# Modulation matrix cut into quarters of shift and scale columns, three of them multiplied between the first projection products

### What is the reference?

```python
c_act = jax.nn.silu(c)
ada = c_act @ w_ada[l] + b_ada[l]                  # 1024 -> 3 * 1024
shift, scale, gate = jnp.split(ada, 3, axis=-1)
h = rms_norm(x) * (1.0 + scale[:, None, :]) + shift[:, None, :]
p = h @ w_in[l]                                    # 1024 tokens, 1024 -> D_IN
(qa, ka, va, lra, ga, ...) = split_columns(p)
log_alpha = jax.nn.log_sigmoid(lra @ w_gla_gate2[l] + b_gla_gate[l]) / GLA_GATE_TAU
```

### Which lines change?

Each of four pieces of the modulation matrix now holds 256 shift columns and the 256 scale columns that belong to them, so that one piece serves two blocks of hT. The first projection chunk is loaded in two halves, the first with a semaphore of its own, and it stands in the queue behind the first modulation piece and ahead of the other three. TensorE multiplies only piece 0 before the projection; pieces 1, 2 and 3 come in the projection's blocks 1, 3 and 5. The order on ScalarE and VectorE follows.

```diff
-    for c in range(6):
+    for c in range(4, 6):
         table[f"ada{c}"] = KB, 512, [(0, "w_ada", 0, c * 512, 512)]
+    for g in range(4):
+        table[f"modulation{g}"] = KB, 512, [(0, "w_ada", 0, g * 256, 256), (256, "w_ada", 0, D + g * 256, 256)]
...
-        sp.dma_start(v, laid).then_inc(self.landed[i], 16)
+        if n == 0:
+            sp.dma_start(v[:, 0:KB // 2, :], laid[:, 0:KB // 2, :]).then_inc(self.first_half_landed, 16)
+            sp.dma_start(v[:, KB // 2:KB, :], laid[:, KB // 2:KB, :]).then_inc(self.landed[i], 16)
+        else:
+            sp.dma_start(v, laid).then_inc(self.landed[i], 16)
...
-            ada_load(0)
-            sp.dma_start(ada[1][:, 0:4, :], k.laid["ada2"][:, 0:4, :]).then_inc(ada_in[1], 16)
-            sp.dma_start(ada[1][:, 4:8, :], k.laid["ada2"][:, 4:8, :]).then_inc(ada1_rest_in, 16)
+            sp.dma_start(ada[0][:, 0:4, :], k.laid["modulation0"][:, 0:4, :]).then_inc(ada_in[0], 16)
+            sp.dma_start(ada[0][:, 4:8, :], k.laid["modulation0"][:, 4:8, :]).then_inc(ada0_rest_in, 16)
             k.w.load_up_to(sp, k.c_qka)
+            ada_load(1)
             ada_load(2)
             ada_load(3)
...
             rows_stored(0)
-            rows_stored(1)
-            for b in range(4):
+            for b in (0, 1):
+                rounded(b)
                 split[k.c_qka].split_act(act, blocks=(b,))
-                rounded(b)
-            split[k.c_qka].split_act(act, blocks=range(4, KB))
-            rows_stored(2)
-            rows_stored(3)
-            for b in range(4, KB):
-                rounded(b)
+            split[k.c_qka].split_act(act, blocks=(2, 3))
+            for c in (1, 2, 3):
+                rows_stored(c)
+                rounded(2 * c)
+                rounded(2 * c + 1)
+                if c == 1:
+                    split[k.c_qka].split_act(act, blocks=range(4, KB))
...
             rows(0)
             cols(0)
-            rows(1)
-            cols(1)
...
             for b in range(KB):
-                if b in (1, 2):
-                    rows(b + 1)
-                for following in {0: (1,), 1: (2, 3), 2: ()}.get(b, (b + 1,) if b < KB - 1 else ()):
-                    lra(following)
-                if b == 1:
-                    cols(2)
+                if b % 2 == 0:
+                    lra(b + 1)
                 pe.wait_ge(h_split, b + 1)
-                proj.pe_block(pe, 0, 3, b)
-                if b == 2:
-                    cols(3)
-                proj.pe_block(pe, 3, FIRST, b)
+                if b % 2 and b < KB - 1:
+                    rows((b + 1) // 2)
+                    proj.pe_block(pe, 0, 2, b)
+                    cols((b + 1) // 2)
+                    proj.pe_block(pe, 2, 5, b)
+                    lra(b + 1)
+                    proj.pe_block(pe, 5, FIRST, b)
+                else:
+                    proj.pe_block(pe, 0, FIRST, b)
...
+                two = slice(2 * c, 2 * c + 2)
                 dve.wait_ge(cols_mm, c + 1)
+                V.tensor_tensor(k.shiftcol[:, two], bank(6)[:, 0:2], bcol[:, two], ALU.add).then_inc(cols_done, 1)
+                V.scalar_tensor_tensor(out=k.scalecol[:, two], in0=bank(6)[:, 2:4], scalar=1.0,
+                                       in1=bcol[:, KB + 2 * c:KB + 2 * c + 2], op0=ALU.add, op1=ALU.add).then_inc(cols_done, 1)
+                dve.wait_ge(cols_done, 2 * c + 2)
...
+            dve.wait_ge(k.w.first_half_landed, 16)
+            for c in range(4):
+                column(c)
+                modulate(2 * c)
+                modulate(2 * c + 1)
+                for b in (2 * c, 2 * c + 1):
+                    rest(b)
+                    if c == 0:
+                        split[k.c_qka].rest(dve, V, b)
+                if c == 0:
+                    split[k.c_qka].rest(dve, V, 2)
+                    split[k.c_qka].rest(dve, V, 3)
+                if c == 1:
+                    k.w.wait(dve, k.c_qka)
+                    for b in range(4, KB):
+                        split[k.c_qka].rest(dve, V, b)
```

More of the change, by code:

```diff
@@ L108, in __init__ @@
         self.landed = [nc.alloc_semaphore(name=f"weights_landed_{i}") for i in range(self.IN_FLIGHT)]
+        self.first_half_landed = nc.alloc_semaphore(name="first_weights_half_landed")
         self.freed = {}
@@ L404, in split_act @@
             act.wait_ge(*self.k.w.freed[after])
-        if blocks[0] == 0:
+        if self.n == 0 and blocks[0] == 0:
+            act.wait_ge(self.k.w.first_half_landed, 16)
+        elif blocks[0] == 0 or (self.n == 0 and blocks[0] == KB // 2):
             self.k.w.wait(act, self.n)
@@ L575, in stage_opening @@
     x_in, ada_in = [s(f"x_in_{q}") for q in range(4)], [s(f"ada_in_{c}") for c in range(4)]
-    ada1_rest_in = s("ada_in_1_rest")
+    ada0_rest_in = s("ada_in_0_rest")
     vec_in, gate2_in, silu_done, built, cleared = s("vectors_in"), s("gate2_in"), s("c_silu"), s("constants_built"), s("lra_zeroed")
@@ L586, in stage_opening @@
     bank = lambda n: k.banks[:, n, :]
-    half_of = lambda h: slice(4 * h, 4 * h + 4)
     jobs = []
@@ L601, in _ @@
         def _(sp):
-            ada_load = lambda c: sp.dma_start(ada[c][:, :, :], k.laid[f"ada{(0, 2, 1, 3)[c]}"]).then_inc(ada_in[c], 16)
+            ada_load = lambda c: sp.dma_start(ada[c][:, :, :], k.laid[f"modulation{c}"]).then_inc(ada_in[c], 16)
             for q in range(4):
                 sp.dma_start(x[:, 2 * q:2 * q + 2, :], xd[2 * q:2 * q + 2].rearrange("i p d -> p i d")).then_inc(x_in[q], 16)
-            ada_load(0)
-            sp.dma_start(ada[1][:, 0:4, :], k.laid["ada2"][:, 0:4, :]).then_inc(ada_in[1], 16)
-            sp.dma_start(ada[1][:, 4:8, :], k.laid["ada2"][:, 4:8, :]).then_inc(ada1_rest_in, 16)
+            sp.dma_start(ada[0][:, 0:4, :], k.laid["modulation0"][:, 0:4, :]).then_inc(ada_in[0], 16)
+            sp.dma_start(ada[0][:, 4:8, :], k.laid["modulation0"][:, 4:8, :]).then_inc(ada0_rest_in, 16)
             k.w.load_up_to(sp, k.c_qka)
+            ada_load(1)
             ada_load(2)
@@ L658, in rows_stored @@
                     act.wait_ge(cols_mm, c)
-                    act.wait_ge(cols_done, c)
+                    act.wait_ge(cols_done, 2 * c)
                 nc.scalar.activation(ada_rows[:, :], bank(6), ACT.Copy).then_inc(rows_st, 1)
@@ L705, in rows @@
                 pe.wait_ge(ada_in[c], 16)
-                pe.wait_ge(cols_done, c)
+                pe.wait_ge(cols_done, 2 * c)
                 for b in range(KB):
-                    if c == 1 and b == 4:
-                        pe.wait_ge(ada1_rest_in, 16)
+                    if c == 0 and b == 4:
+                        pe.wait_ge(ada0_rest_in, 16)
                     group = slice(32 * (b % 4), 32 * (b % 4) + 32)
@@ L785, in column @@
             def column(c):
-                half = c // 2
-                blocks = half_of(half)
+                two = slice(2 * c, 2 * c + 2)
                 dve.wait_ge(cols_mm, c + 1)
[L790 to L794, removed]
+                V.tensor_tensor(k.shiftcol[:, two], bank(6)[:, 0:2], bcol[:, two], ALU.add).then_inc(cols_done, 1)
+                V.scalar_tensor_tensor(out=k.scalecol[:, two], in0=bank(6)[:, 2:4], scalar=1.0,
+                                       in1=bcol[:, KB + 2 * c:KB + 2 * c + 2], op0=ALU.add, op1=ALU.add).then_inc(cols_done, 1)
+                dve.wait_ge(cols_done, 2 * c + 2)
             def modulate(b):
@@ L823, in _ @@
             dve.wait_ge(vec_in, 16)
-            column(0)
-            column(1)
             dve.wait_ge(st_act, NT)
             dve.wait_ge(st_dve, NT)
[L828 to L847, removed]
+            dve.wait_ge(k.w.first_half_landed, 16)
[14 more added lines that the diff above has]
+                        split[k.c_qka].rest(dve, V, b)
             split[k.c_va].split_dve(dve)
```

### Where does the old version spend its time?

One profiled execution on the slowest core, in us unless ns is written; L12 is line 12 of the kernel. 1 busy time (PEld: TensorE's weight loads), 2 busy tenths in 40 slices (PEclk: granted clock), 3 DMA queues, 4 the chain that ended last, 5 costly groups with the idle time before them and its releaser, 6 DMA issues. The chain is left out here.

```text
span 1105.0 us, 16355 instructions; the slowest of 8 cores (1086.4 to 1105.0 us)
## 1 busy us (share of the span) xinstructions
PE 1005.7 (91%) x6456; PEld 839.4 (76%) x6456; DVE 561.2 (51%) x1129; ACT 431.9 (39%) x906; POOL 83.7 (8%) x154
## 2 busy tenths in 40 slices
PE   4799989996999999899979999988879798999997
PEld 3467789995899888795557788887478675899963
DVE  4432447454103863435783766556578954235521
ACT  5321623455412354524661232314378425243311
POOL 2000030000001200002002221200000000001100
PEclk9799989998999999899999999997678788999999
DMA  9902000022020002216303100354002227598840
GB/s 277 337 5 77 1 1 1 1 77 77 1 77 1 1 1 67 87 39 211 109 1 103 55 21 21 108 162 156 4 1 77 77 77 229 182 351 295 280 174 19
DMA packets 13746, 106.04 MB, mean 96 GB/s; under 512 B 3355, under 2 KB 4427, under 8 KB 7783
## 3 DMA queue, kind: packets, MB, share of 16 engines
q1 hardware_dynamic: 10694, 102.59, 27.9%
q10 hardware_dynamic: 2912, 2.38, 0.8%
q0 software_dynamic: 64, 0.02, 0.0%
HBM read 103.29 MB, written 0.64 MB: 94 GB/s over the span
## 5 line engine op out<-in xcount | busy, mean ns | idle before, releaser
L320 PE MATMUL banks<-chunk_hi,h_hi_at 128*128 128x256 f32 (+1 forms) x384 | 118.1, 307 | 3.6 <-DVE chunk_lo L427 2.6
L321 PE MATMUL banks<-chunk_lo,h_hi_at 128*128 128x256 f32 (+1 forms) x384 | 116.3, 303 | 0.0
L322 PE MATMUL banks<-chunk_hi,h_lo 128*128 128x256 f32 (+1 forms) x384 | 116.3, 303 | 0.0
L320 PE MATMUL banks<-h_hi_at,chunk_hi 128*128 128x512 f32 x224 | 91.7, 410 | 5.0 <-DVE chunk_lo L427 3.0
L321 PE MATMUL banks<-h_lo,chunk_hi 128*128 128x512 f32 x224 | 89.0, 397 | 0.0
L322 PE MATMUL banks<-h_hi_at,chunk_lo 128*128 128x512 f32 x224 | 88.9, 397 | 0.0
L320 PEld LDWEIGHTS banks<-chunk_hi,h_hi_at 128*128 128x128 f32 x384 | 74.4, 194 | 8.4 <-DVE chunk_lo L427 3.0
L3061 PE MATMUL banks<-ffn_inT,weights_at 128*128 128x130 f32 x704 | 79.1, 274 | 0.0
L3061 PEld LDWEIGHTS banks<-ffn_inT,weights_at 128*128 128x128 f32 x704 | 78.9, 190 | 0.0
L321 PEld LDWEIGHTS banks<-chunk_lo,h_hi_at 128*128 128x128 f32 x384 | 74.4, 194 | 2.5
L322 PEld LDWEIGHTS banks<-chunk_hi,h_lo 128*128 128x128 f32 x384 | 74.3, 193 | 2.6
(11 more groups left out here) (529 smaller groups left out, 2043.7 us busy)
## 6 DMA issues: line engine op xcount, KB each, us to landing
weights_at<-in_chunk_up SPq DMA_DIRECT2D x11, 2048.0 KB, 11.2
weights_at<-in_chunk_out SPq DMA_DIRECT2D x4, 2048.0 KB, 19.5
weights_at<-in_chunk_gate SPq DMA_DIRECT2D x4, 2048.0 KB, 9.1
weights_at<-in_chunk_down SPq DMA_DIRECT2D x4, 2048.0 KB, 10.6
ada_weights<-in_chunk_ada SPq DMA_DIRECT2D x3, 2048.0 KB, 40.4
x_tiles<-in_x SPq DMA_DIRECT2D x4, 1024.0 KB, 12.8
ada_gate_weights<-in_chunk_ada SPq DMA_DIRECT2D x2, 2048.0 KB, 14.2
x_ring<-in_x SPq DMA_DIRECT2D x8, 512.0 KB, 3.4
```

What stands on the lines that cost most here:

```text
L320: nc.tensor.matmul(out, a_hi, b_hi, start=start, stop=False)
L321: nc.tensor.matmul(out, a_hi, b_lo, start=False, stop=False)
L322: return nc.tensor.matmul(out, a_lo, b_hi, start=False, stop=stop)
```

### How long did it take before?

| what | value |
|---|---|
| time, median of 3 runs | 1105.73 us (1104.26 to 1108.58) |
| profiled execution, time | 1106.75 us |
| its span, slowest core (2) | 1105.0 us |
| spans of all cores | 1086.4 to 1105.0 us |
| granted clock, core 2, mean | 0.932 |
| TensorE matmuls busy | 1005.7 us (91%) |
| VectorE, ScalarE busy | 561.2 us (51%), 431.9 us (39%) |

### Faster or slower?

Faster: a run takes 0.93% less time than it did.

The changed kernel takes 1097.37 us (median of 8 runs, from 1095.73), the kernel before 1106.94 us beside it (median of 8 runs, from 1101.84): ratio 0.9907, 95% interval 0.9883 to 0.9930. That is 9.6 us. The comparison leaves out one disturbed execution of the changed kernel, of 1150.1 us.

The account below looks back on a forecast made before the run. TensorE was taken to bound the kernel, nearly unbroken after its first projection product. That product 7.5 us earlier less 2.6 for passes gave 4.9 us: 1105.7 - 4.9 = 1100.8, predicted as 1101.0 us, range 1096.5 to 1105.5.

Parts of the forecast that it names:

- The start: Opening stage: modulation starts about 7.0 us earlier, at about 30.5, and the first projection product 7.5 us earlier, at 34.8.
- The price of the passes: Between projection products: one more row pass and column pass, 1.92 and 0.95 us, less overlap about 2.6 us paid back.
- No wait for the second quarter: Projection: the second quarter lands about 39.35 us, TensorE comes to it at about 40.4; no wait, but little slack.
- The rival: a clock that stays low for longer: First two projection blocks: sparse work and passes prolong the low clock, costing 6 us, giving 1107; slower had chance 0.08.
- The gain is kept to the end: Projection and all that follows in order on TensorE should keep most of the 4.9 us gain, giving 1100.8.
- The whole time: Whole kernel: predicted 1101.0 us, range 1096.5 to 1105.5, from a gain of 4.9 us.
- within 0.5%: Whole kernel: a time within 0.5% of the kernel before, chance 0.51; the bound is 5.5 us.
- faster: Whole kernel: faster than the kernel before by over 0.5%, chance 0.41; the gain lay just under the 5.5 us bound.
- 1105.7 - 4.9: Whole kernel: the time before, 1105.7 us, less the summed gain of 4.9 us, giving 1100.8.

### Why was the prediction right in its mechanism and short in its size?

**The main cause.** The kernel measured 9.6 us faster, and two things make that up. The change's own part is 4.9 us on a mean core and 5.8 on the slowest core of a die. The rest, 3.8 us by difference, is put down to a granted clock of 0.81 that slowed two cores of the kernel before and none of the changed kernel in the two profiled executions that are compared.

The change's part starts with the first projection product, which comes 7.0 us earlier (35.1 for 42.1 us in the mean of eight cores), because one piece of the modulation matrix now serves two blocks of hT completely and because the projection's weights are loaded ahead of the other pieces. It takes both. With the quarters kept and the weights put back behind the second piece, the opening stage's last product (the 384th, the last of 512 columns) started at 147.5 us, later than the 145.7 of the kernel before. With the weights moved ahead and the old pieces kept, it started at 151.8. With both it starts at 142.4.

**The start, forecast 7.5 us earlier, at 34.8 us.** Measured 7.0, at 35.1. The order of steps was the forecast one: modulation, rounding, first lra product, h_lo, chunk_lo, product. The first half of the weights was there in time, as forecast: ScalarE rounded it at 33.48 us without a wait.

**The price of the passes, forecast 2.6 us for the one pair more that stands between products.** Too small, for two reasons. With all three pairs left out, the products took 98.1 us from the first to the last in place of 107.3: 3.0 us a pair. The rows hold that sum, 1.85 us for the row pass and 0.81 for the column pass, and a restart that had been left out: the first product after anything else takes 0.50 us for 0.39, and a pair breaks the stream of products twice. The second reason is the clock. On the four cores that kept the full clock the product phase, from the first product to the 384th, grew by the forecast 2.6 us (106.2 for 103.6, with the kernel before's own slow products and waits in the 103.6); on the four that fell it grew by 4.8. The mean is 3.7 (107.3 for 103.6), and so the opening stage ends 3.3 us earlier in the mean (142.4 for 145.7), not 4.9, and 1.7 earlier on its last core (145.2 for 146.9).

**No wait for the second quarter, forecast.** Right on the slowest core, missed on four others. The forecast had TensorE come at 40.4 us and the load at 39.35. On the slowest core the load landed at 39.65 and TensorE came at 43.74, after a later first product (36.56) and slow products. On the four cores that kept the full clock, whose first products came at 33.5 to 34.3 us, the load landed at 38.0 to 38.9; TensorE stood idle for 0.2 to 0.7 us and began 0.1 us after it. The slack that was called little was used up there.

**The rival: a clock that stays low for longer, forecast to cost 6 us and give 1107.** Half of it happened. Four cores ran at half clock for some 10 us from 31 us on, and slow products lasted until 42.67 us on core 3. Four others never fell in this stage, while in the kernel before all eight did; in a second profile of the changed kernel five fell and three didn't. The product phase took 108.4 us on the first four and 106.2 on the others: 2.2 us, not 6. With small products in TensorE's gaps no core fell, all eight took 105.7, and the last core was through its 384th product 3.2 us sooner.

**The gain is kept to the end, forecast.** Borne out as far as the scatter allows. Cores without the 0.81 level (mean clock of 0.948 or more) have a span of 1094.7 us in the kernel before (62 cores of 21 executions) and 1089.8 in the changed one (82 of 15): 4.9 us less, plus or minus 1.8. In the traces such cores take 948.7 us from the 384th product to the end in the kernel before (6 cores) and 945.8 in the changed one (12 cores of two profiles), with 938 to 954 from core to core: no later stage takes the gain back. Leaving the three pairs out moved the end of the opening stage by 9.7 us and such cores' span by 9.6, plus or minus 3.2.

**The whole time, forecast 1101.0 from 4.9 us of gain, with "within 0.5%" likelier than "faster".** Measured 1097.4, 9.6 us faster, so the likelier of the two did not come. The step that failed is "1105.7 - 4.9": it took the time before as that of a slowest core without any loss of clock beyond the half-clock stretches. It wasn't. In the profiled execution cores 2 and 3, the two slowest, ran from 734 to 892 us at 0.81 of the clock. They took 959.6 us from their 384th product to the end where the other six took 948.7 in the mean, and the next slowest core had a span of 1099.9 us for their 1105.0 and 1104.6. Over dies on which all four cores are without that level, the slowest core has 1100.1 us before (7 dies) and 1094.3 after (17 dies), 5.8 us less; that much is put down to the change. The other 3.8 of the 9.6 us are left by difference. The 0.81 level is their likely cause: no counted execution of the changed kernel has a core below 0.948. But of the eight executions of the kernel before only the profiled one has its clocks on record, so for the other seven this is inferred. Spans and clocks of the eight cores, already in the profile before, would have shown it.

**What stays open.** Whether the change makes the 0.81 level rarer. On one chip, in turn, it came to 68 of 96 core spans of the kernel before and to 34 of 56 of the changed one; that speaks against a large effect and can't exclude a small one. Whether the 4.9 us at the end against 3.3 at the end of the opening stage (and 5.8 against 1.7 for the slowest cores) is more than scatter isn't shown either. Nor is what the cut of the first weights into two halves adds to their early place in the queue.

### What carries over to other kernels?

Where a stage can't start before two loads are through, cut the data so that the first load serves the first block of work completely, and then give its place in the queue to the next thing that this block needs. Here the cut without the early weights made the stage end 1.8 us later, and the early weights without the cut 6.1 us later. Price work that is moved into a stream of products at its start-to-start time plus a restart for every break (3.0 us here, where the two passes alone are 2.7), and look for a wait for a load on the core that comes to it first, since the slowest core can hide it. Before a difference of less than 1% is put down to an edit, compare the clocks of the slowest cores, and then the cores that show no extra loss of clock.

### What did the runs show of the hardware?

**A level of 0.81 between the full clock and half of it.** Seen on cores 2 and 3 of the kernel before (mean clocks 0.932 and 0.931, all others 0.954 or more). With the weights put back behind the second piece it was on cores 0 and 1 (0.914 and 0.912) while cores 2 and 3 of the same die had 0.966 and 0.954. In the eight traces it comes to pairs of cores, 0 and 1, 2 and 3, 4 and 5, 6 and 7: 18 pairs met it, in each of them both cores within 0.3 us of each other, and no core met it without its neighbour. It first comes at 451 to 472 us in 12 of the 18, at 734 to 764 in three, and at 47 to 178 in three. It differs from one execution to the next and from chip to chip. The Trainium skill, "TensorE: Matmul & The Clock Gate", Part 1, tells of a peak-current limiter that takes the clock to 13/16 once a third core of a die runs dense matmuls. The level agrees (0.8125 in the trace's clock records). The page of the Trainium skill has it take the whole die; here two cores of a die had it and two not in the kernel before, in other runs all four, and the measurement decides.

**Half clock after sparse work.** In the kernel before TensorE waited for loads and columns between 30 and 42 us and all eight cores fell to the 1.2 GHz level (mean granted clock 0.54 to 0.74 from 30 to 45 us); in the changed kernel, with shorter gaps there, four of eight fell (0.66) and four stayed at 1.00, in its second profile five fell; with the gaps filled, none. The same page of the Trainium skill, Part 1, says that activity releases the throttle; by that, these traces agree.
